# Hybrid attention/SSM layer step: turning, SSM stage and feed-forward as one program, with attention's half of the output projection in 24 units

## What was changed

The turning stage, the SSM stage and the feed-forward block become one block: the SSM stage's five programs are run at the head of the feed-forward's, so no barrier stands between them. Attention's half of the output projection (`a` 0 to 3) is taken out of the eight products and made in 24 units of 12 matmuls (`halves_of`): ten lie between steps of the SSM stage, two ahead of the gated unit, six after its blocks 0 to 2, six after its end. Each unit is copied by ScalarE into `partial`; for `d` 0 to 5 the 128x1032 partial rows go to DRAM and come back. GpSimd adds each partial to its row of x (`add_partial`), which is read back from DRAM row by row into `xs`; rows 4 to 7 lie where the units' operand `mix_rest` was. The products of the output projection keep `a` 4 to 7, 36 matmuls each. `inputs` and `states` of the SSM stage are each made in two parts. Lines removed from the SSM stage are left out below, where the new function does the same.

```diff
-def stage_turn_attention(nc, k):   
...
+    k.xs = [at(f"xs{d}", [P, TOK], F32, (143264 if d < 4 else k.off_mix) + 4 * TOK * (d % 4))[0] for d in range(KD)]
...
+    FIRST, LATER_PAIRS, LAST_HALVES = 10, 3, 6
+    def half_bank(u):
+        if u < FIRST:
+            return 4 + u % 4
+        return (3, 7)[u % 2] if u >= FIRST + 2 else 6 + u % 2
...
+    def ssm_sync(sp):
+        def load_wf(d):
+            sp.dma_start(k.wf_raw[:, d % 2], w_out_rows[:, 0:4, d * P:d * P + P]).then_inc(wf_in[d % 2], 16)
+        def load_x(d):
+            sp.dma_start(k.xs[d][:], k.x_kept[:, d * TOK:(d + 1) * TOK]).then_inc(xs_in[d], 16)
+        def load_partial(d):
+            if d:
+                sp.wait_ge(k.xs_ready, d)
+            sp.wait_ge(part_out, 16 * (d + 1))
+            sp.dma_start(k.part_back[:], partials[d]).then_inc(part_in, 16)
+        for d in range(2):
+            load_wf(d)
+        sp.wait_ge(*k.u_stored)
...
+        for d in range(KD):
+            if d + 2 < KD:
+                sp.wait_ge(half_done, 3 * (d + 1))
+                load_wf(d + 2)
+            if d < 6:
+                sp.wait_ge(part_kept, 3 * (d + 1))
+                if d:
+                    sp.wait_ge(part_out, 16 * d)
+                sp.dma_start(partials[d], k.partial[:, d % 2]).then_inc(part_out, 16)
+            if d == 3:
+                sp.wait_ge(tz_done, 1)
+                sp.wait_ge(y_ready, 4)
+                for x in range(4):
+                    load_x(x)
+                sp.wait_ge(h_made, 2)
+                for n in range(2):
+                    sp.dma_start(k.wo_raw[:, n], w_out_rows[:, 4:8, n * P:n * P + P]).then_inc(k.wo_in[n], 16)
+                sp.wait_ge(ends_taken, 1)
+            if 3 <= d < 7:
+                load_partial(d - 3)
+        sp.wait_ge(half_done, 3 * KD)
+        for d in range(4, KD):
+            load_x(d)
+        for d in range(4, 6):
+            load_partial(d)
...
+    def ssm_tensor(pe):
+        for n in (1, 0):
             for j in range(NJ):
                 for g2 in range(2):
+                    mm = pe.matmul(k.ps[PS * g2:PS * g2 + PS, 4 * n + j // 4, j % 4 * P:j % 4 * P + P],
+                                   k.BT[:, n, j, PS * g2:PS * g2 + PS], k.uc[:, 2 * j + g2, :], start=True, stop=True)
+            mm.then_inc(bu, 1)
+        def halves_of(first, last):
+            for u in range(first, last):
+                d, c = divmod(u, 3)
+                if u == 0:
+                    pe.wait_ge(att_split, 4)
+                if c == 0:
+                    pe.wait_ge(wf_upper, d + 1)
+                    pe.wait_ge(wf_split, d + 1)
+                if 4 <= u < FIRST:
+                    pe.wait_ge(part_kept, u - 3)
+                if u > FIRST + 2:
+                    pe.wait_ge(part_kept, u - 1)
+                bank = half_bank(u)
+                for a in range(4):
+                    for m, (w, x) in enumerate(((k.wf_up, k.att_up), (k.wf_up, k.mix_rest), (k.wf_rest, k.att_up))):
+                        mm = pe.matmul(k.ps[:, bank, 0:TG], w[:, d % 2, a, :], x[:, a, c * TG:c * TG + TG],
+                                       start=(a == 0 and m == 0), stop=(a == 3 and m == 2))
+                mm.then_inc(half_done, 1)
+        pe.wait_ge(s_read, 1)
+        halves_of(0, 3)
+        pe.wait_ge(s_read, 2)
+        pe.wait_ge(h_in, 32)
+        for n in range(2):
+            mm = pe.transpose(k.ps[:, 3, n * P:n * P + P], k.hrow[:, n], k.ident[:])
+        mm.then_inc(h_turned, 1)
...
+        halves_of(3, 5)
+        pe.wait_ge(cw_back, 16)
+        pe.wait_ge(k0_in, 16)
...
+        halves_of(5, 7)
+        pe.wait_ge(ys_kept, 2)
...
+        halves_of(7, 8)
+        pe.wait_ge(tz_in, 16 * CH)
+        pe.wait_ge(bus_read, 1)
...
+        for bank in range(3):
+            open_bank(bank)
+        pe.wait_ge(ysT_kept, 1)
+        open_bank(3)
+        for g in range(G // 2):
+            inputs(g)
+        halves_of(8, FIRST)
+        for n in range(2):
+            pe.wait_ge(h_made, n + 1)
+            states(n, 0)
+        pe.wait_ge(part_kept, FIRST)
+        for bank in range(4, 8):
+            open_bank(bank)
+        for g in range(G // 2, G):
+            mm = inputs(g)
+        mm.then_inc(tz_done, 1)
+        for n in range(2):
+            states(n, 1)
...
+        halves_of(FIRST, FIRST + 2)
+        pe.wait_ge(ysT_rest, 1)
+        for b in range(4):
+            pe.wait_ge(wg_rest, b + 1)
+            for z in (1, 0):
+                if b:
+                    pe.wait_ge(sigm if z else glu_out, b)
+                elif z:
+                    pe.wait_ge(part_kept, FIRST + 2)
...
+                mm.then_inc(ends_turned, 1)
+                pe.wait_ge(ends_kept, 2)
+            if b < LATER_PAIRS:
+                halves_of(FIRST + 2 + 2 * b, FIRST + 4 + 2 * b)
+        halves_of(3 * KD - LAST_HALVES, 3 * KD)
+    def ssm_gpsimd(pool):
+        def wf_low(d):
+            pool.wait_ge(wf_upper, d + 1)
+            pool.tensor_tensor(k.wf_rest[:, d % 2], k.wf_raw[:, d % 2], k.wf_up[:, d % 2].bitcast(F32), ALU.subtract).then_inc(wf_split, 1)
+        def add_partial(d):
+            pool.wait_ge(xs_in[d], 16)
+            if d < 6:
+                pool.wait_ge(part_in, 16 * (d + 1))
+            else:
+                pool.wait_ge(part_kept, 3 * (d + 1))
+            pool.tensor_tensor(k.xs[d][:], k.xs[d][:], k.part_back[:] if d < 6 else k.partial[:, d % 2], ALU.add).then_inc(k.xs_ready, 1)
+        pool.memset(k.TZ[:], 0.0).then_inc(zeroed, 1)
+        wf_low(0)
+        pool.wait_ge(pb_back, 16)
+        pool.tensor_copy(k.decay[:], bc(k.PB[:, 4], 2, NCH)).then_inc(decayed, 1)
...
+        for d in range(1, 5):
+            wf_low(d)
+        pool.wait_ge(w_in, 16)
+        pool.wait_ge(tz_done, 1)
+        for b in range(4):
...
+        for d in range(5, KD):
+            wf_low(d)
+            add_partial(d - 5)
+        for d in range(2):
+            pool.wait_ge(k.wo_upper, d + 1)
+            pool.tensor_tensor(k.wo_rest[:, d], k.wo_raw[:, d], k.wo_up[:, d].bitcast(F32), ALU.subtract).then_inc(k.wo_split, 1)
+        add_partial(3)
+        for d in range(4, KD):
+            add_partial(d)
...
+        def wf_high(d):
+            act.wait_ge(wf_in[d % 2], 16 * (d // 2 + 1))
+            if d >= 2:
+                act.wait_ge(half_done, 3 * (d - 1))
+            act.activation(k.wf_up[:, d % 2], k.wf_raw[:, d % 2], ACT.Copy).then_inc(wf_upper, 1)
+        def keep_halves(first, last):
+            for u in range(first, last):
+                d, c = divmod(u, 3)
+                act.wait_ge(half_done, u + 1)
+                if c == 0 and d >= 2:
+                    act.wait_ge(part_out, 16 * (d - 1))
+                act.activation(k.partial[:, d % 2, c * TG:(c + 1) * TG], k.ps[:, half_bank(u), 0:TG], ACT.Copy).then_inc(part_kept, 1)
+                if c == 2 and d + 2 < KD:
+                    wf_high(d + 2)
+        act.wait_ge(t_kept_act, 4)
+        act.wait_ge(t_kept_dve, 5)
+        for a in range(4):
+            act.activation(k.att_up[:, a], k.mixT[:, a], ACT.Copy).then_inc(att_upper, 1)
+            if a in (0, 2):
+                wf_high(a // 2)
+        keep_halves(0, 3)
...
+        def mix_high(a):
+            act.wait_ge(glu_out, a - 3)
+            act.activation(k.mix_up[:, a], k.mixT[:, a], ACT.Copy).then_inc(k.m_upper, 1)
+        def wo_high(d):
+            act.wait_ge(k.wo_in[d], 16)
+            act.activation(k.wo_up[:, d], k.wo_raw[:, d], ACT.Copy).then_inc(k.wo_upper, 1)
+        mix_high(4)
+        keep_halves(FIRST + 2, FIRST + 4)
+        for b in range(1, 4):
+            sigmoid(b)
+            mix_high(4 + b)
+            if b < LATER_PAIRS:
+                keep_halves(FIRST + 2 + 2 * b, FIRST + 4 + 2 * b)
+                wo_high(b - 1)
+        keep_halves(3 * KD - LAST_HALVES, 3 * KD)
+        act.wait_ge(ssm_out, 64)
...
+        for a in range(4):
+            dve.wait_ge(att_upper, a + 1)
+            dve.tensor_tensor(k.mix_rest[:, a], k.mixT[:, a], k.att_up[:, a].bitcast(F32), ALU.subtract).then_inc(att_split, 1)
+        dve.wait_ge(k.e_back, 16)
...
+            dve.wait_ge(k.m_upper, b + 1)
+            dve.tensor_tensor(k.mix_rest[:, 4 + b], k.mixT[:, 4 + b], k.mix_up[:, 4 + b].bitcast(F32), ALU.subtract).then_inc(k.m_split, 1)
...
+    wo_in, wo_upper, wo_split = k.wo_in, k.wo_upper, k.wo_split
     o_product, o_added, squared, pooled, x_again_out = S("o_product"), S("o_added"), S("squared_ffn"), S("pooled_ffn"), S("x_spilled_again")
     gained, e_upper, e_split = S("x_gained"), S("e_upper"), S("e_split")
     hist_in, hist_turned, hist_kept, hist_out = S("hist_in"), S("hist_turned"), S("hist_kept"), S("hist_out")
...
     with nc.Block() as block:
         @block.sync
         def _(sp):
+            k.front.sync(sp)
             def load_wo(d):
-                sp.dma_start(k.wo_raw[:, d % 2], w_out[:, :, d * P:d * P + P]).then_inc(wo_in[d % 2], 16)
```

(87 more changed lines are left out.)

362 lines of the change are left out of this document (197 added, 165 removed).

## What the kernel has to compute

```python
def prompt_layer(x, p):
    h = rmsnorm(x, p['norm_mix'])
    q, kvc_rows, kvs_rows, kvw_rows, gl, u = project_in(h, p['w_in'])
    ...
    o_nsa = o.swapaxes(0, 1).reshape(b, t, NSA_WIDTH)          # attention, 512 columns
    y_ssm, h_re, h_im = ssm_scan(u, None, None, p)
    x = x + jnp.concatenate([o_nsa, ssm_glu(y_ssm, p)], axis=-1) @ p['w_out']
    x, conv_state = ffn_block(x, jnp.zeros((b, CONV_W - 1, 2 * D_FF), x.dtype), p)

def ssm_glu(y, p):
    z = jax.nn.gelu(y) @ p['w_glu'] + p['b_glu']
    za, zb = jnp.split(z, 2, axis=-1)
    return za * jax.nn.sigmoid(zb)
```

## Baseline

| what | value |
|---|---|
| median of 3 executions | 1779.04 us (1771.89 to 1779.94) |
| the profiled execution | 1780.89 us, its span in the trace 1779.2 us |
| TensorE busy | 1611.6 us, 91% of the span |
| VectorE, ScalarE, GpSimd busy | 66%, 37%, 49% |
| turning starts, attention's last work ends | 764.9 us |
| first matmul of the gated unit | 834.9 us |
| first matmul of the output projection | 892.0 us |
| last add of the output projection | 994.5 us |
| granted clock over the span | 0.949 |

### One profiled run, no edit

How to read it: one execution, slowest core, us unless ns; L and a number is a source line. 1 busy time by engine, 2 the same in 40 slices (tenths; PEclk the granted TensorE clock), 3 DMA queues, 4 the chain that set the end, 5 groups by cost and what they waited for, 6 DMA issues and landing times. The chain is left out here.

```text
span 1779.2 us, 29759 instructions
## 1 busy us (share of the span) xinstructions
PE 1611.6 (91%) x11957; PEld 1431.2 (80%) x11958; DVE 1168.8 (66%) x1658; ACT 655.3 (37%) x1071; POOL 879.1 (49%) x641
## 2 busy tenths in 40 slices
PE   7998999789989998878899899999999998889997
PEld 7997999655555554457899889999999997888997
DVE  4895157765444444048132689898999998888876
ACT  6132046545433443212134443333333335433322
POOL 2122100312222111213025588888888889999983
PEclk9999979899999998978989999999999998999998
DMA  7435435123333333561124112222222222344312
GB/s 259 91 120 167 144 148 195 58 66 106 105 120 118 95 95 142 189 191 75 33 55 119 60 48 72 72 81 82 78 73 76 81 76 93 120 144 132 96 48 96
DMA packets 138464, 187.73 MB, mean 106 GB/s; under 512 B 19259, under 2 KB 114019, under 8 KB 136097
## 3 DMA queue, kind: packets, MB, share of 16 engines
q1 hardware_dynamic: 124476, 125.10, 22.6%
q0 software_dynamic: 13200, 60.30, 10.0%
q10 hardware_dynamic: 652, 0.43, 0.1%
HBM read 149.48 MB, written 40.69 MB: 107 GB/s over the span
## 5 line engine op out<-in xcount | busy, mean ns | idle before, releaser
L2772 POOL TENSOR_TENSOR w_rest<-w_raw,w_up 128x1024 fp32r<-128x1024 f32 x88 | 213.2, 2453 | 6.1 <-ACT w_up L2604 4.4
L2467 PE MATMUL ps<-s_up,w_up 128*128 128x258 f32 x704 | 146.6, 290 | 20.8 <-DVE hu L2917 15.5
L2960 DVE SCALAR_TENSOR_TENSOR cv<-hu,ccol,cv 128x1024 f32<-128x1024 f32 x88 | 157.6, 1791 | 1.5 <-ACT cv L2649 0.7
L2765 POOL TENSOR_TENSOR w_raw<-w_raw 128x512 f32<-128x512 f32 x88 | 150.1, 1706 | 13.4 <-DMA w_raw<-in_w_up 8.2
L1577 POOL DMA_INDIRECT unit<-in_cache_kv_sel,rows x64 | 60.5, 946 | 186.7 <-PE ps L1358 97.7
L2563 PE MATMUL ps<-g_up,wd_up 128*128 128x258 f32 x616 | 130.6, 294 | 23.5 <-DVE acc L3018 10.8
L2844 POOL TENSOR_TENSOR wd_rest<-wd_raw,wd_up 128x256 fp32r<-128x256 f32 (+2 forms) x120 | 143.3, 1227 | 4.4 <-ACT wd_up L2679 2.6
L2649 ACT ACTIVATE cv<-hu,ccol 128x1032 f32<-128x1032 f32 x44 | 55.1, 1252 | 241.6 <-DVE hu L2946 241.6
L2467 PE MATMUL ps<-s_rest,w_up 128*128 128x258 f32 x704 | 143.2, 285 | 0.0
L2467 PE MATMUL ps<-s_up,w_rest 128*128 128x258 f32 x704 | 143.1, 285 | 0.0
L1673 DVE TENSOR_REDUCE top<-ps 128x1 f32<-128x384 f32 (+4 forms) x124 | 71.2, 586 | 107.6 <-PE ps L1256 63.2
(11 more groups left out here) (527 smaller groups left out, 4375.5 us busy)
## 6 DMA issues: line engine op xcount, KB each, us to landing
w_raw<-in_w_up SPq DMA_DIRECT2D x44, 512.0 KB, 4.2
g_kept<-cv SPq DMA_DIRECT2D x22, 516.0 KB, 3.1
g_raw<-g_kept SPq DMA_DIRECT2D x22, 516.0 KB, 5.5
wd_raw<-in_w_down SPq DMA_DIRECT2D x88, 128.0 KB, 2.6
unit<-in_cache_kv_win POOLq DMA_DIRECT2D x16, 512.0 KB, 3.8
x_kept<-xT SPq DMA_DIRECT2D x1, 4128.0 KB, 13.2
xT<-x_kept SPq DMA_DIRECT2D x1, 4128.0 KB, 18.4
x_kept_again<-added_row SPq DMA_DIRECT2D x8, 516.0 KB, 3.1
```

The source lines that it names most:

```text
L2467: mm = pe.matmul(k.ps[:, bank + c, 0:HQ], ws[f % 2][:, w, a, :], xs[block][:, a, c * HQ:(c + 1) * HQ], start=(block in OPENS and a == 0 an ...
L2765: pool.tensor_tensor(raw(o), raw(a), raw(b), op).then_inc(w_sum, 1)
L2772: pool.tensor_tensor(group(k.w_rest[f % 2], g), group(k.w_raw[f % 2], g), group(k.w_up[f % 2], g).bitcast(F32), ALU.subtract).then_inc(w_s ...
L2960: dve.scalar_tensor_tensor(k.cv[:, z, 0:SEQ], hu[:, z, 1 - n:SEQ + 1 - n], w, k.cv[:, z, 0:SEQ], ALU.mult, ALU.add)
```

## A guess before measuring

TensorE was taken as the limit most of the time, so only idle time could be gained. With 74 us from 919, the last product ends near 993 against 994, about 1 us off 1779.0: 1778 us, range 1763 to 1793.

## Timing with the edit

The edit cost 0.77% of the run time.

| what | before | after |
|---|---|---|
| median | 1777.82 us (6 executions, 1771.89 to 1779.94) | 1788.96 us (6 executions, 1787.16 to 1798.37) |
| ratio after to before | | 1.0077, 95% interval 1.006 to 1.0094 |
| span of the traced execution | 1779.2 us | 1786.2 us |
| TensorE busy | 1611.6 us | 1614.1 us |

A forecast was written before the change was run, and what follows sets the result against it.

The forecast's parts named there:

- the side that had been given 0.23: Whole kernel: slower by over 0.5%, chance 0.23; within 0.5% had 0.45 and faster by over 0.5% had 0.32.
- that the units give back what they take: Attention's half of the output projection: 24 units at 1.9 us each cost 45.5 us on TensorE, moved and not removed.
- the output projection: Behind the last unit at 919: product 2 some 29 us later, waiting for GpSimd's adds; last product near 993, 74 us from 919.
- the start of the gated unit: End of the SSM stage: the gated unit starts 12 us later, at 847 instead of 835.
- the idle time to be filled: TensorE's gains: 9.4 us before the output projection, about 8 us inside VectorE's chain, about 7 us at the SSM stage's start.
- The alternative named as strongest: Halved output projection: after each TensorE wait three matmuls take 1.06 us instead of 0.63, adding some 12 us, giving 1790.

## Looking back

### Why the prediction missed the direction

The prediction said 1778 us, no change to speak of; the kernel took 1789 us, 0.8% more, inside the range of 1763 to 1793 but on the side that had been given 0.23.

**The main cause.** The moved work filled next to none of TensorE's idle time ahead of the gated unit (16.9 us before, 16.5 after), and two orders in the queues of the other engines made TensorE wait anew. (1) Behind the last of the 24 units (the pieces of 12 matmuls in which attention's half was made), the loads of the history rows and of the weights, and the rests of the weights, stand behind the return of the partial results from DRAM and GpSimd's adds of rows 4 to 7: the third of the eight products of the output projection (product 2) began 14.5 us after product 1 ended, 9.6 us of them idle. With only these loads, adds and one rest put in another order the kernel took 8.5 us less (ratio to the kernel before 1.0029 instead of 1.0077). (2) In the SSM stage ScalarE stood 13.8 us until attention's weight 2 had landed, whose load stood behind the 2048 KB of w_glu, before it copied the sample state that TensorE's next step needs; TensorE waited 4.3 us for the copy. With the copy first the kernel took 6 us less (1.0042). With both, and all 24 units as they were, the ratio is 1.0006 (0.9995 to 1.0016): beyond the two orders the measured times show no loss.

**Right: that the units give back what they take.** The prediction put the cost of 24 units at 45.5 us, moved and not removed. From the turning to the last add TensorE was busy 199.2 us before and 199.7 after.

**Right: the output projection.** It forecast 74 us from the last unit to the last product, and that product 2 waits for GpSimd's adds. It took 74.2 us. It put product 2 at 29 us behind the last unit; it came at 26. The wait for the history rows, 8.9 us of that, was not named, and one term was added wrongly: 2.6 MB at the rate of the 4128 KB load (18.4 us) are 11.5 us and not 13. So order (1) was in the forecast as a cost, and is not what turned its sign. That the kernel with both orders mended lands on the forecast of no change is in part luck: it gets there by an output projection of 67.7 us, which had been forecast at 74.

**Wrong: the start of the gated unit.** This is the step that failed. It was forecast 12 us later than before, counted from the turning 82 us instead of 70; it came at 92.8. The last unit was forecast to end 154 us after the turning and ended at 162.4, so 8.4 us of the 10.8 are left there. The term that failed is the idle time to be filled, put at about 7 us at the stage's start and 8 us inside VectorE's chain: twelve units of 1.9 us, 22.8 us, stand ahead of the gated unit, and a start 12 us later means that 10.8 us of TensorE's idle time go. (The prediction names only ten of the twelve there, 19 us; for these it is 7 us. It counts eight in and behind the gated unit, where twelve stand; its 72 us from there to the last unit came out as 69.6.) TensorE's idle time in this stretch went from 16.9 to 16.5 us: next to nothing was filled. Two waits took the place of the old ones.

At the start, the wait for VectorE to free the banks grew from 4.8 to 7.0 us, as the input products ended 7.6 us earlier but VectorE freed the banks only 5.4 us earlier; with the wait for the sample state's load (4.5 us) gone, the idle time there went from 9.8 to 7.9 us: 1.9 us were gained of the 7. VectorE's rests of attention's output, the last three of them 7.0 us, end just where its first pass begins; whether another order would help was not tried.

The second is the new wait for ScalarE's copy, 4.3 us, which the prediction does not have: it took that copy as done when TensorE came to it. In the changed kernel the small products with K (the sample tokens' step that needs this copy) start 43.5 us after the turning, and with eleven of twelve matmuls of ten units left out they start at 44.0: it is ScalarE's order that fixes them. With that order mended the gated unit started at 86.3 us, and at 88.3 with both orders mended, 4.5 to 6.5 us earlier. In these two traces TensorE's idle time ahead of the gated unit is 12.5 and 12.6 us, 4 us less, about the length of the wait; the rest is matmuls that ran faster. One trace is good to about 1 us here: in two kernels with the changed SSM stage as it was, the gated unit started at 94.0 us.

**Moved, and not lost: the clock in the SSM stage.** The units there were counted at 1.9 us each. The two units before the products with K took 6.3 us and the two behind them 6.2, instead of 3.8, at a granted clock of 0.59; the first three took 7.5 us instead of 5.7. Together that is 6.7 us over the count (2.5 + 2.4 + 1.8). These are stretches of the changed kernel, in us from the span's start, with TensorE's busy time behind the length and the granted clock as the third figure from the end; the second is the small products with K, at 1.2 GHz throughout:

```profile
790.80:797.10 6.30, 6.30 (x26) 6.08 (x24) 6.19 (x4) 0.00 (x0) 0.00 (x0) 0.59 0.81 267
...
801.40:808.00 6.60, 6.55 (x193) 4.97 (x193) 6.60 (x3) 2.16 (x4) 2.79 (x1) 0.50 0.01 2
808.00:814.20 6.20, 6.20 (x29) 6.02 (x24) 2.83 (x2) 1.09 (x3) 0.00 (x0) 0.59 0.19 58
```

But the stage's old matmuls ran faster by nearly as much: the turning's transposes, the input products, the products of the sample inputs and the first 32 of the later inputs took 6.3, 8.9, 6.9 and 5.2 us before, and 5.4, 7.2, 4.6 and 3.7 after, 6.5 us less. TensorE's busy time in the stretch rose by 23.2 us (53.1 to 76.3), where twelve units at full clock are 22.8. So by the busy time the clock is at most 0.4 us of what the forecast missed; the rest is idle time. No run changes the clock by itself, so this is read from the traces and not tested.

**How much the chain can hide.** With all twelve early units put behind the chain the gated unit started at 98.8 us, 5.9 us later than in the changed kernel. That edit also frees ScalarE's copy of the sample state, so the fair comparison is with the kernels in which the copy comes first: 86.3 and 88.3 us. By these, 10.5 to 12.5 of the ten units' 19 us are hidden in the chain, and the wait for the copy took about half of that back. And the stage in its new order is no faster by itself: with no unit in the chain TensorE's last transposes ended 73.5 us after the turning, against 70.4 before. In the changed kernel VectorE's chain ended 5 us earlier than before (52.9 us after the turning instead of 57.9), but that did not help: the states' second half and the second half of the inputs run on TensorE behind the units, and VectorE then stood idle for 27.2 us where it had waited 2.8.

**The alternative named as strongest** was slower, at 1790 us, because each wait in the halved output projection would be followed by matmuls at the low clock. The time came close to it, the reason did not hold: that stretch took the 74 us that had been forecast, and the loss over the forecast lay ahead of it. Such matmuls are there, at product 2 and at product 6: their first four groups of three took 3.4 and 3.5 us where they take 1.9 at full clock, some 3 us together and not 12.

**GpSimd's four sums before weight 6** make the last long pause, 7.6 us. With the rests of weights 6 and 7 taken first the pause fell to 1.5 us, but the feed-forward's first result came 1.1 us later, counted from the last unit: the kernel stayed at a ratio of 1.0082 (1.0058 to 1.0106). In this order GpSimd's work shows in the feed-forward instead; no other order was tried.

**What stays open.** With both orders mended TensorE is still idle 27.2 us from the turning to the last add (225.5 - 198.3), against 30.4 before, so the mended kernel gains 4.1 us there, of which 1.8 are left at the feed-forward's first result; a gain of that size is not resolved in the measured times. Whether inputs and states made in one part each would give back the 3.1 us of the new order was not tried.

### What to carry to other kernels

Work put into the gaps of an engine brings its own loads, copies and splits, and these enter the queues of the other engines: for every step that the busy engine already had there, look up what now stands ahead of it in ScalarE's, GpSimd's and SyncE's order, and what that waits for. Before work is moved, subtract: TensorE's idle time was 30 us in this part and spread over some ten waits, so a perfect fill was worth less than 2% and one badly placed wait of 9 us took a third of it. When a stage gets shorter, check whether its suppliers (here weights at 36 matmuls each and rows coming back from DRAM) keep the new pace, for they were hidden by the old one.

### What the runs showed of the hardware

A transfer of 256 KB issued 0.4 us behind one of 2048 KB on the same queue landed 9.0 us after its issue; over the five such loads of this stretch, this one among them, the median is 3.1 us and the shortest 3.0. The 2048 KB took 8.7 us, so the small one landed 0.7 us after the large one. The Trainium skill, in "DMA: Bandwidth & Descriptors", section "Queues, rings and completion order", says that on each DMA engine the descriptors of a ring are consumed in ring order; the trace agrees.

TensorE can be busy and still be given the low clock. After a pause of 4.3 us it was busy for 6.55 of 6.6 us with matmuls of small tiles (16x8 and 64x8, 16 columns each) and was granted 0.50, which is 1.2 GHz throughout; the dense 344-column matmuls right behind them began 0.287 us apart instead of 0.158. With ScalarE's copy moved forward there was no pause, and the same small matmuls were granted 0.93 and, with both orders mended, 0.98; but the dense matmuls right behind them again began at the low clock (0.50 over 5.4 us and 0.61 over 4.0 us). The same followed the 128 matmuls of the sample inputs (16x64, 8 columns each): dense units at 1.00 before them, 0.82 over their 4.5 us, 0.59 over the two units behind. So the small matmuls neither brought the high clock back nor kept it. The Trainium skill, in "TensorE: Matmul & The Clock Gate", section "What's actually happening", names the two levels, 1.2 and 2.4 GHz, and says that they follow how busy the array has recently been; the trace agrees on the levels, and here TensorE had an instruction under way all the time while the clock fell.
